# Memory's operand without its root, x turned between the first chunks, and four modulation units in another product

**Profiler page.** How to read it: one execution, slowest core, us unless ns; L and a number is a source line. 1 busy time by engine, 2 the same in 40 slices (tenths; PEclk the granted TensorE clock), 3 DMA queues, 4 the chain that set the end, 5 groups by cost and what they waited for, 6 DMA issues and landing times.

```text
span 1926.3 us, 26091 instructions
## 1 busy us (share of the span) xinstructions
PE 1786.3 (93%) x10209; PEld 1523.4 (79%) x10209; DVE 1381.1 (72%) x2174; ACT 808.3 (42%) x1273; POOL 13.1 (1%) x26
## 2 busy tenths in 40 slices
PE   7999988997888888999999999998889999999987
PEld 6899988987877867877877777776887877777676
DVE  4788759778899787878688768777782566656544
ACT  6544365633435454233333232233452454445343
POOL 1000000000000000000000000000000010000000
PEclk9999999999999979999999999999899999999989
DMA  6588744525666434345455555554341564343343
GB/s 209 184 269 264 237 146 157 185 88 168 200 217 215 158 120 133 110 163 169 139 169 181 177 173 177 185 193 144 110 136 55 157 214 152 112 139 126 110 134 129
DMA packets 169634, 313.13 MB, mean 163 GB/s; under 512 B 15036, under 2 KB 23592, under 8 KB 169512
## 3 DMA queue, kind: packets, MB, share of 16 engines
q1 hardware_dynamic: 162176, 305.70, 49.2%
q10 hardware_dynamic: 6248, 3.62, 0.7%
q0 software_dynamic: 1088, 2.15, 0.4%
HBM read 309.33 MB, written 2.10 MB: 162 GB/s over the span
## 4 chain that ended last, share of the span: by engine, by line
PE 54%; DVE 6%; ACT 3%; issue 1%; DMA 0%; DVEq 0%; ACTq 0%
PE bank L509 14%; PE bank L511 14%; PE bank L510 14%; DVE w_low L319 2%; PE bank L2631 2%; PE bank L2899 2%; PE bank L2900 2%; PE bank L2901 1%; PE bank L2650 1%; PE bank L2630 1%; PE bank L446 1%; ACT w_high L309 1%; PE bank L2641 1%; DVE big L686 1%; DVE big L2474 0%
## 5 line engine op out<-in xcount | busy, mean ns | idle before, releaser
L509 PE MATMUL bank<-operand,w_high 128*128 128x256 f32 (+1 forms) x2448 | 798.8, 326 | 69.8 <-DVE w_low L319 43.0
L511 PE MATMUL bank<-operand,w_low 128*128 128x256 f32 (+1 forms) x2448 | 786.5, 321 | 0.0
L510 PE MATMUL bank<-operand,w_high 128*128 128x256 f32 (+1 forms) x2448 | 786.5, 321 | 0.0
L319 DVE TENSOR_TENSOR w_low<-raw,w_high 128x1024 fp32r<-128x1024 f32 (+4 forms) x416 | 454.2, 1127 | 179.2 <-ACT w_high L309 177.7
L509 PEld LDWEIGHTS bank<-operand,w_high 128*128 128x128 f32 x2448 | 479.0, 196 | 122.8 <-DVE w_low L319 47.7
L309 ACT ACTIVATE w_high<-raw 128x1024 fp32r<-128x1024 f32 (+4 forms) x416 | 394.3, 980 | 426.7 <-PE bank L511 209.0
L510 PEld LDWEIGHTS bank<-operand,w_high 128*128 128x128 f32 x2448 | 479.3, 196 | 31.2 <-issue 0.7
L511 PEld LDWEIGHTS bank<-operand,w_low 128*128 128x128 f32 x2448 | 478.5, 195 | 30.4
L426 DVE SCALAR_TENSOR_TENSOR ada_acc<-ada_raw,silu_c,ada_acc 128x512 f32<-128x512 f32 x660 | 452.2, 745 | 11.3 <-DMA ada_raw<-in_ada_w 7.8
L509 PE MATMUL bank<-operand_small,w_high 128*128 128x512 f32 (+1 forms) x320 | 123.6, 386 | 5.4 <-DVE big L408 3.3
L510 PE MATMUL bank<-operand_small,w_high 128*128 128x512 f32 (+1 forms) x320 | 119.7, 374 | 0.0
(11 more groups left out here) (375 smaller groups left out, 1567.2 us busy)
## 6 DMA issues: line engine op xcount, KB each, us to landing
ada_raw<-in_ada_w SPq DMA_DIRECT2D x192, 512.0 KB, 4.0
raw<-in_w_in SPq DMA_DIRECT2D x96, 512.0 KB, 4.8
raw<-in_pool_w_in SPq DMA_DIRECT2D x64, 512.0 KB, 5.2
raw<-in_mla_w_in SPq DMA_DIRECT2D x48, 512.0 KB, 4.5
raw<-in_w_out SPq DMA_DIRECT2D x32, 512.0 KB, 5.7
raw<-in_pool_w_out SPq DMA_DIRECT2D x32, 512.0 KB, 5.7
raw<-in_mla_w_out SPq DMA_DIRECT2D x32, 512.0 KB, 4.3
raw<-in_xa_wkv SPq DMA_DIRECT2D x16, 512.0 KB, 4.5
```

Of the source, the lines that this page charges most:

```text
L319: ins = nc.vector.tensor_sub(view(LO[:, slot, ks, :], False), view(RAW[:, slot, ks, :], True), view(HI[:, slot, ks, :], False).bitcast(F32))
L509: pe.matmul(out_, hi, x[:, 0, :], start=first, stop=False, skip_group_check=True)
L510: pe.matmul(out_, hi, x[:, 1, :], start=False, stop=False, skip_group_check=True)
L511: return pe.matmul(out_, lo, x[:, 0, :], start=False, stop=last, skip_group_check=True)
```

**Old kernel.**

| what | before |
|---|---|
| median of the runs | 1929.22 us |
| the profiled execution's own time | 1928.11 us |
| its span | 1926.3 us |
| TensorE busy | 1786.3 us (93%) |
| VectorE busy | 1381.1 us (72%) |
| ScalarE busy | 808.3 us (42%) |
| VectorE idle before the first unit of a block, until a bank of the block's sum (L422 <- L446) | 60.8 us, 10 times |
| TensorE before a product's first pass, until a low part (L509 <- L319) | 43.0 of 69.8 us idle |

**Reference program.**

```python
def rms_norm(x, g):
    return x * lax.rsqrt(jnp.mean(x * x, axis=-1, keepdims=True) + 1e-6) * g

# first block: x (1, 256, 2048), mem (1, 256, 2048), all float32
h = rms_norm(x, mix_norm_g);  p = h @ w_in          # then three mixers and w_out
hm = rms_norm(mem, mem_norm_g)
k, v = jnp.split(hm @ wkv, 2, axis=-1)              # wkv (2048, 1024): the product kv
# second block, two layers i, on the latents x and on ctx
shift, scale, gate = jnp.split(silu(c) @ ada_w[i] + ada_b[i], 3, axis=-1)   # ada_w[i] (2048, 6144)
y = pool_branch(...)                                # its last product is po: (2048 x 2048), two sequences
```

**Modification.** Memory is multiplied by its gain and split into high and low parts without its root. The root is taken later, into a tile of its own (`RMEM`), and multiplies the product of `kv` where VectorE takes it from the bank (before, ScalarE copied it). VectorE instead of ScalarE moves memory's turned tiles. The turning of x moves from ahead of the first `kv` chunk to behind the first two chunks, the sums of memory's squares to behind the third and those of x behind the fourth. The four modulation units of `kv` go to `po`, whose last chunk of each group has three in place of two, so all units from `win_a` to `po` carry numbers lower by four. The first `kv` chunk is loaded ahead of x, and one copy of modulation rows moves from the last `mixo` chunk to the first `xq` chunk.

```diff
-    kv = Product("kv", wkv, 4, 2, 4, 1, "copy1", half=1, dest=XAK, banks=5)
+    kv = Product("kv", wkv, 4, 2, 4, 1, "root1", half=1, dest=XAK, banks=5)
...
-    ada = {win_a: 1, xo: 1, po: 2}
+    ada = {win_a: 1, xo: 1}
...
-    SPARSE = {kv: {(0, 2): 1, (0, 3): 1, (1, 0): 1, (1, 1): 1},
-              win_c: {divmod(c, 4): n for c, n in ((3, 1), (7, 1), (8, 1), (9, 1), (10, 2), (11, 1), (12, 1), (15, 1),
+    SPARSE = {win_c: {divmod(c, 4): n for c, n in ((3, 1), (7, 1), (8, 1), (9, 1), (10, 2), (11, 1), (12, 1), (15, 1),
                                                    (21, 2), (22, 2), (23, 1))},
...
-              mixo: {(i, j): 2 for i in range(4) for j in range(2)}}
+              mixo: {(i, j): 2 for i in range(4) for j in range(2)},
+              po: {(i, j): 3 if j == 3 else 2 for i in range(4) for j in range(4)}}
...
-                    nc.vector.tensor_tensor(d, PB[p.bank[i, n]][:, 0:T], RST[:, :], ALU.mult).then_inc(dve_freed, 1)
+                    nc.vector.tensor_tensor(d, PB[p.bank[i, n]][:, 0:T], RMEM if p is kv else RST[:, :], ALU.mult).then_inc(dve_freed, 1)
...
+        def dve_turn(dve, q, kk):
+            banks = TURNED_BANK[q]
+            dve.wait_ge(tr_done, 8 * q + kk + 1)
+            d = BIG[:, XDEST[q] + 2 * kk:XDEST[q] + 2 * kk + 2, :].rearrange("p k t -> p (k t)")
+            nc.vector.tensor_copy(d, PB[banks[kk % len(banks)]][:, :]).then_inc(tr_free, 1)
...
             setup.wait(pe, "ones")
-            for q in range(4):
-                sums("m", q)
-            for kk in range(8):
-                pe_turn(pe, 1, kk)
             front_dve.wait(pe, "pv")
+            pe.wait_ge(tr_free, 8)
             for i in range(2):
                 for j in range(4):
                     if i == 0:
                         front_dve.wait(pe, "lm", j)
-                    pe_chunk(pe, kv, i, j, slab_after(kv, i, j))
-                    if (i, j) in ((0, 0), (0, 1)):
-                        if j == 0:
-                            pe.wait_ge(tr_free, 16)
-                        sums("x", 2 * j)
-                        sums("x", 2 * j + 1)
+                    pe_chunk(pe, kv, i, j)
+                    if i == 0 and j < 2:
+                        for kk in range(4 * j, 4 * j + 4):
+                            pe_turn(pe, 1, kk)
+                    if (i, j) == (0, 2):
+                        sums("m", 7, SQM_F)
+                    if (i, j) == (0, 3):
+                        pe.wait_ge(tr_free, 16)
+                        sums("x", 5, SQX_F)
+                        front_act.wait(pe, "rm")
...
+            def memory_high(q):
+                if q == 0:
+                    front_dve.wait(act, "pv")
+                act.wait_ge(tr_free, 2 * q + 2)
+                for k in range(4 * q, 4 * q + 4):
+                    ins = s(XS[:, k, 0, T:2 * T], tile(CT0 + k), ACT.Copy, scale=V["mem_g"][:, k:k + 1])
+                front_act.inc(ins, "hm", q)
...
+            def memory_low(q):
+                front_act.wait(dve, "hm", q)
+                for k in range(4 * q, 4 * q + 4):
+                    ins = v.scalar_tensor_tensor(XS[:, k, 1, T:2 * T], tile(CT0 + k), V["mem_g"][:, k:k + 1],
+                                                 XS[:, k, 0, T:2 * T].bitcast(F32), ALU.mult, ALU.subtract)
+                st.inc(ins, "lm", q)
...
         def sp_front(sp):
             sp_turn(sp, 0, a["mem"][0])
+            sp_chunk(sp, kv, 0, 0)
             sp_turn(sp, 1, a["x"][0])
-            sp_product(sp, kv)
+            for c in range(1, 8):
+                sp_chunk(sp, kv, *divmod(c, 4))
...
-                if c == 7:
-                    act_rows(act, 0, 8)
...
                 if j == 0:
+                    act_rows(act, 0, 8)
                     operand(3)
```

More of the change, by code:

```diff
@@ L610, in act_product, with dve_product @@
                 act_evac(act, p, p.groups - 1)
-        def dve_product(dve, p):
+        def dve_product(dve, p, former=None):
             for i in range(p.groups):
@@ L616, in dve_product @@
                         dve_low(dve, p, i, j)
+                    if former and i == 0 and j == 0:
+                        dve_evac(dve, former, former.groups - 1)
                     dve_ada(dve, p, i, j)
@@ L734, in dve_setup @@
             setup.inc(nc.vector.memset(PICK[:, 47:48], 1.0), "pick1")
-        front_pe = steps("front_pe", [("m", q) for q in range(4)] + [("x", q) for q in range(4)])
+        front_pe = steps("front_pe", [("m",), ("x",)])
         root_table = sem("root_table")
[L738 to L742, removed]
+        RMEM = tile(76)
+        front_act = steps("front_act_steps", [("hm", q) for q in range(4)] + [("m", q) for q in range(4)]
+                          + [("x", q) for q in range(4)] + [("rm",), ("gx", 0), ("gx", 1), ("rx",), ("hx", 0), ("hx", 1),
+                          ("gx", 2), ("gx", 3), ("hx", 2), ("hx", 3)])
+        front_dve = steps("front_dve_steps", [("pv",)] + [("lm", q) for q in range(4)] + [("rm",), ("rx",), ("nx", 0), ("nx", 1),
                           ("lx", 0), ("lx", 1), ("nx", 2), ("lx", 2), ("nx", 3), ("lx", 3)])
-        SQF = [BIG[:, 64:68, :], BIG[:, 68:72, :], BIG[:, 40:44, :], BIG[:, 44:48, :]]
+        SQM_F = [BIG[:, t0:t0 + 4, :] for t0 in (64, 68, 56, 60)]
+        SQX_F = [BIG[:, t0:t0 + 4, :] for t0 in (40, 44, 48, 52)]
         HFX = [BIG[:, 72:76, :], BIG[:, 68:72, :]]
@@ L757, in pe_front, with sums @@
             ins.then_inc(vec_turned, 1)
[L759 to L764, removed]
+            def sums(key, bank, squares):
+                for q in range(4):
+                    front_act.wait(pe, key, q)
+                    for k in range(4):
+                        ins = pe.matmul(PB[bank][:, 0:T], ones[:, :], squares[q][:, k, :],
+                                        start=q == 0 and k == 0, stop=q == 3 and k == 3)
+                front_pe.inc(ins, key)
             setup.wait(pe, "ones")
-            for q in range(4):
-                sums("m", q)
-            for kk in range(8):
-                pe_turn(pe, 1, kk)
             front_dve.wait(pe, "pv")
+            pe.wait_ge(tr_free, 8)
             for i in range(2):
@@ L789, in act_front @@
             s(small[:, 63:64], EPS, ACT.Sqrt).then_inc(root_table, 1)
[L790 to L797, removed]
-            act_high(act, kv, 0, 0)
-            front_pe.wait(act, "m", 3)
@@ L800, in act_front @@
-            front_act.inc(s(RST[:, :], PB[0][:, 0:T], ACT.Sqrt, bias=EPS, scale=1.0 / D), "rm")
-            for kk in range(2):
-                act_turn(act, 1, kk)
-            for q in range(4):
[L804 to L815, removed]
+            def memory_high(q):
[5 more added lines that the diff above has]
+                front_act.inc(ins, "hm", q)
@@ new lines, in squares @@
+            def squares(key, q):
+                front_act.inc(s(SQM_F[q], four_of(CT0, q), ACT.Square) if key == "m" else s(SQX_F[q], four_of(0, q), ACT.Square),
+                              key, q)
+            memory_high(0)
+            act_high(act, kv, 0, 0)
+            memory_high(1)
+            act_high(act, kv, 0, 1)
+            memory_high(2)
+            memory_high(3)
+            for kk in range(4):
+                act_turn(act, 1, kk)
+            squares("m", 0)
+            squares("m", 1)
@@ L817, in gained @@
+            act_high(act, kv, 0, 2)
+            for kk in range(4, 8):
+                act_turn(act, 1, kk)
+            squares("m", 2)
+            squares("m", 3)
+            act_high(act, kv, 0, 3)
+            act.wait_ge(tr_free, 16)
+            for q in range(4):
+                squares("x", q)
+            front_pe.wait(act, "m")
+            front_act.inc(s(RMEM, PB[7][:, 0:T], ACT.Sqrt, bias=EPS, scale=1.0 / D), "rm")
             def gained(q):
-                if q == 1:
-                    front_pe.wait(act, "x", 3)
@@ L828, in high @@
                 front_act.inc(s(operand_of(0, q, 0), HFX[q % 2], ACT.Copy), "hx", q)
-            act_high(act, kv, 0, 2)
+            act_high(act, kv, 1, 0)
             gained(0)
-            act_high(act, kv, 0, 3)
             gained(1)
+            front_pe.wait(act, "x")
             front_act.inc(s(RST[:, :], PB[5][:, 0:T], ACT.Sqrt, bias=EPS, scale=1.0 / D), "rx")
-            act_high(act, kv, 1, 0)
-            act_evac(act, kv, 0)
+            for v, name in enumerate(("c", "c_ctx")):
+                s(SC[:, v, :], V[name], ACT.Sigmoid).then_inc(sc_act, 1)
             high(0)
@@ L842, in act_front @@
             high(2)
+            act_high(act, kv, 1, 3)
             high(3)
-            act_high(act, kv, 1, 3)
-            act_product(act, win_a, former=kv, last=False)
+            act_product(act, win_a, last=False)
             act.dma_start(LW[:, 0:4], a["lru_wa"][0].rearrange("g i o -> i g o")).then_inc(lw_in, 16)
@@ L860, in dve_front @@
             dve_setup(dve)
+            for kk in range(8):
+                dve_turn(dve, 0, kk)
```

(45 more changed lines are left out.)

**After the run.** New time over old: 1.0073, so slower.

The changed kernel takes 1942.12 us (median of six runs, 1940.51 to 1947.04) against 1929.84 us for the kernel before (six runs): a ratio of 1.0073 with a 95% interval of 1.0057 to 1.0089, so about 14 us slower by the ratio (12.3 by the medians). The forecast was slower, 1935 us; the measured time lies just above its range, 1927 to 1941 us.

The account below looks back on a forecast made before the run. TensorE was taken to bound the front, the end of `win_c` and `po`; -3.5 (front) - 5 (`win_c`) + 14.5 (`po`) = +6 us gave 1935 us, range 1927 to 1941.

Parts of the forecast that it names:

- `po`, forecast 14.5 us lost: In `po`, block edges inside chunks (1, 1) and (3, 0) make TensorE stand; with slower clock, 14.5 us lost.
- The two idle stretches: In `po`, TensorE stands about 4 us at chunk (1, 1) and about 7.4 us at chunk (3, 0).
- slow clock, forecast as 3: In `po`, a slower clock after each idle stretch, as at the first chunk, adds perhaps 3 us in all.
- `win_c`, forecast 5 us gained: At the end of `win_c`, chunk 22's block edge moves between chunks, ending VectorE's 5.73 us wait: 5 us gained.
- Front, forecast 3.5 us gained: Front, through `kv`: 1.5 us from the earlier start, some 2 us from VectorE without units and x split sooner.
- The share of 1.5 us for the earlier start: Front: `kv` starts 14 us sooner, but sums and turns of x move behind that start, leaving near 1.5 us.
- The way named for a faster end: Front keeps most of its 14 us, `po` loses only 11 us of bare idle: 1924 us; chance of faster 0.12.

**Why the prediction was right in direction and too small.**

The main cause is as forecast. Four more modulation units in the pool's output product `po`, three at the end of each group, shifted the units' numbers so that twice a block of eight ended inside a chunk. Its second unit opens the next block, and VectorE waited there for TensorE's sum of the block that had ended, with the low part of the next chunk's weights still undone; TensorE stood 3.90 and 7.49 us for that low part. With VectorE's order alone turned at those two chunks (low part ahead of the waiting unit) the kernel took 1928.28 us, against 1942.12 with the change and 1929.4 to 1929.8 without it. That is most of the units' price and not all: with the new front and the old numbers the kernel took 1925.19 us.

- **`po`, forecast 14.5 us lost, measured 16.0.** The two idle stretches were forecast at 4 and 7.4 us and measured 3.90 and 7.49. From the passes of TensorE, `po` past its first chunks lost 16.0 us, so some 4.6 us were slow clock, forecast as 3: behind the 7.49 us gap the granted clock stood at 0.50, the level of 1.2 GHz, for 6 us of work, and 512-column passes began every 0.43 us instead of every 0.23. The Trainium skill, page "TensorE: Matmul & The Clock Gate", section "Wait — 56ns, not 53.3ns?", has 426.7 ns from start to start for back-to-back matmuls of 512 columns while the array is cold. The trace agrees with its 0.43.
- **`win_c`, forecast 5 us gained, measured 0.6: this is the step that failed.** In chunk 22, the last but one, the end of a block lay between the chunk's two units. The step took VectorE's wait of 5.73 us there, for the block's sum, as 5 us of TensorE's that would be gained once the block ended between chunks. TensorE's own gap behind that sum was 3.51 us (kernel before):

```profile
471.58 0.39 PE L509 MATMUL bank<-operand,w_high 128*128 128x256 f32 x1 [3.51 <-DVE w_low L319]
```

  That gap went: chunk 22 started 4.2 us ahead of before, the last chunk of `win_c` 8.9. But 1.9 of these 4.6 us are only the sum, done later, and the block's end, now behind the first chunk of the next product, had a wait of nearly the same size ahead of the sum (kernel after):

```profile
479.55 2.85 PE L446 MATMUL bank<-ada_acc,row_picker 128*48 128x512 f32 x4 [3.16 <-DVE ada_acc L426]
```

  In this stretch VectorE is the fuller engine: in the kernel before it is busy for 162.2 of the 185 us from 455 to 640, TensorE for 154.9. TensorE now stands for VectorE's last unit at all four sums of the stretch, 0.89 to 3.16 us each; before, at three of four. At `xq`, the product that follows, the kernel was 3.3 us ahead, 2.7 of which it had from the front: of the 5 us, 0.6 stayed. How much stays is not fixed by where the blocks end: with the four units moved and the old front kept, blocks ended in the same chunks, and 3.0 us stayed at `xq`. Each of the two is one profiled execution, and what makes the difference is open.
- **Between the gate products and `po`, nothing forecast, 2.6 us lost.** Early in `po` TensorE waits for VectorE to free its banks. Before, a block's sum (1.9 us) was done ahead of `po`'s first chunk, and 3.33 us of that wait were still to go; after, the sum fell into a full stretch behind it, and the wait was 5.45 us:

```profile
1151.60 0.80 PE L509 MATMUL bank<-operand_small,w_high 128*128 128x512 f32 x1 [5.45 <-DVE big L408]
```

  It goes with the numbers: with the old front and the units moved, the wait was 5.44 us too, and with the new front and the old numbers 3.33.
- **Front, forecast 3.5 us gained, measured 2.7.** The first chunk of memory's product `kv` was forecast 14 us sooner, at 20.6 us; it started 15.3 sooner, at 19.54, and nearly all of that went into the sums and turns put behind it, as forecast. The share of 1.5 us for the earlier start is not shown, however: with the four units alone taken out of `kv` and the old front kept, `win_a`, the product behind it, started at 92.0 us, with the whole change at 92.35. The new front with the units still in `kv` was not run, so its own share is open. With the units in `win_b` and all later numbers as before, the new front took 1925.19 us, 0.9984 of before (0.9972 to 0.9995).

The sum by the trace: -2.7 - 0.6 - 0.4 (on the way to `po`) + 2.6 + 16.0 = +14.9 at the end of `po`, where the forecast had -3.5 - 5 + 14.5 = +6. The first chunk of `cq` gave back 0.5, and the two spans end 14.7 us apart.

The way named for a faster end, a front that keeps most of its 14 us, did not come: its condition was that the stalls went as the start came sooner, but gaps of 2.36, 0.37 and 1.63 us stood in the second half of `kv` and ahead of `win_a`, where before there were 0.71, 0.21 and 3.23.

**What to carry to other kernels.**

When numbered pieces of work are dealt out over chunks, and every n-th has a hand-over to another engine, moving a few of them moves every hand-over behind: list where each falls before and after. A hand-over inside a chunk leaves no gap if the next chunk's inputs are prepared ahead of the wait; turning the order gave back some 15 us here. Size a wait by the gap of the engine that bounds the kernel (3.51 us here), not by that of the engine which waits for it (5.73). And where another engine is the fuller one, a wait that an edit takes away can come back at the next hand-over, as 3.16 us of it did here.

**What was not expected of the hardware.**

Half speed lasted well past the gap: behind 7.49 us of idle the clock stood at 0.50 until about 1320.1 us, 6.1 us of work in the chunk, while behind the 3.90 us gap it was back after about 3.4 us of work, at 1227.9. The price of these two gaps of TensorE was their length and 40% more (11.4 us of gap, some 4.6 us lost in slow passes). Not every gap paid it: behind the 3.51 us gap ahead of the last chunk of `win_c`, in the kernel before, the granted clock stayed at 1.00, and behind one of 3.13 us in `po`, with the units dealt out another way, it fell to 0.50.
